# Two modulated mixers: all 31 convolution taps of two channel tiles added on GpSimd, their products made on ScalarE

**Trace summary.** The page is one execution under the profiler, slowest core; times in us unless marked ns, Lnnn a source line. Parts: engine busy times, 40 slices in busy tenths (PEclk is TensorE's granted clock), DMA queues, the critical chain, the costliest instruction groups (busy, mean ns, idle before and its releaser), DMA issues.

```text
span 1750.5 us, 26503 instructions
## 1 busy us (share of the span) xinstructions
PE 1718.0 (98%) x11172; PEld 1544.2 (88%) x11172; DVE 1369.5 (78%) x1851; ACT 960.2 (55%) x1242; POOL 221.5 (13%) x167
## 2 busy tenths in 40 slices
PE   9999999999999999999999999999999999999997
PEld 8888998988888888889888899898888998988886
DVE  7997765798789888787988779878755698787654
ACT  6554455655455544566554467846533578655433
POOL 1000000310120001050000136200001074000000
PEclk9999999999999999999999999999999999999999
DMA  7667542566676666525676554344555444344552
GB/s 288 257 259 260 208 146 95 219 235 258 259 267 264 263 230 252 193 97 216 240 265 247 212 179 157 121 168 161 187 184 190 145 168 139 128 156 181 192 192 72
DMA packets 53240, 348.15 MB, mean 199 GB/s; under 512 B 6769, under 2 KB 10370, under 8 KB 13186
## 3 DMA queue, kind: packets, MB, share of 16 engines
q1 hardware_dynamic: 53122, 346.46, 54.1%
HBM read 345.39 MB, written 1.05 MB: 198 GB/s over the span
## 4 chain that ended last, share of the span: by engine, by line
PE 91%; DVE 4%; ACT 4%; DMA 0%; issue 0%; SPq 0%; ACTq 0%; DVEq 0%
PE bank L951 41%; PE bank L950 21%; PE bank L903 8%; PE bank L905 8%; PE bank L904 8%; ACT wh L1513 1%; DVE wl L2009 1%; ACT xn L1879 1%; PE bank L932 1%; DVE bank L2507 0%; PE bank L1465 0%; DVE x L2640 0%; PE bank L1382 0%; PE bank L1291 0%; DVE rstd L2651 0%; PE bank L1300 0%
## 5 line engine op out<-in xcount | busy, mean ns | idle before, releaser
L2009 DVE TENSOR_TENSOR wl<-raw,wh 128x2048 fp32r<-128x2048 f32 (+1 forms) x277 | 637.0, 2301 | 215.7 <-ACT wh L1513 214.4
L951 PE MATMUL bank<-xx,wh 128*128 128x512 f32 x1920 | 669.9, 393 | 0.0
L1513 ACT ACTIVATE wh<-raw 128x2048 fp32r<-128x2048 f32 (+1 forms) x277 | 522.3, 1886 | 253.3 <-DMA raw<-in_chunks 253.2
L950 PE MATMUL bank<-xx,wl 128*128 128x256 f32 x1920 | 540.7, 282 | 5.0 <-DVE xx L2451 2.8
L951 PEld LDWEIGHTS bank<-xx,wh 128*128 128x128 f32 x1920 | 360.1, 188 | 79.9
L951 PE MATMUL bank<-hx,wh 128*128 128x512 f32 x1216 | 425.0, 394 | 0.0
L950 PEld LDWEIGHTS bank<-xx,wl 128*128 128x128 f32 x1920 | 363.6, 189 | 8.0 <-issue 3.9
L950 PE MATMUL bank<-hx,wl 128*128 128x256 f32 x1216 | 341.3, 281 | 0.0
L903 PE MATMUL bank<-xx,wh 128*128 128x256 f32 x1008 | 291.1, 289 | 3.7 <-DVE xx L2451 2.4
L904 PE MATMUL bank<-xx,wh 128*128 128x256 f32 x1008 | 285.0, 283 | 0.0
L905 PE MATMUL bank<-xx,wl 128*128 128x256 f32 x1008 | 284.9, 283 | 0.0
(11 more groups left out here) (339 smaller groups left out, 1901.8 us busy)
## 6 DMA issues: line engine op xcount, KB each, us to landing
raw<-in_chunks SPq DMA_DIRECT2D x262, 1024.0 KB, 4.8
arena<-in_ada SPq DMA_DIRECT2D x48, 1024.0 KB, 7.0
raw<-in_chunks SPq DMA_DIRECT2D x16, 768.0 KB, 4.3
arena<-in_bias_rows SPq DMA_DIRECT2D x1, 2048.0 KB, 13.5
x<-in_x SPq DMA_DIRECT2D x2, 512.0 KB, 5.9
raw<-in_chunks SPq DMA_DIRECT2D x2, 512.0 KB, 7.2
arena<-in_w_uk SPq DMA_DIRECT2D x1, 1024.0 KB, 4.9
arena<-in_w_uv SPq DMA_DIRECT2D x1, 1024.0 KB, 9.0
```

Of the source, the lines that this page charges most:

```text
L950: pe.matmul(o[:, 0:T], lo_w, halves[:, 0, :], start=start, stop=False, skip_group_check=True)
L951: return pe.matmul(o.rearrange("p (h t) -> p h t", h=2), hi_w, halves, start=False, stop=stop, skip_group_check=True)
L1513: act.activation(wh[:, c % RING, at], raw[:, c % RING, at], ACT.Copy).then_inc(hi_made.sem, 1)
L2009: dve.tensor_tensor(wl[:, c % RING, at], raw[:, c % RING, at], wh[:, c % RING, at].bitcast(F32), ALU.subtract).then_inc(lo_made.sem, 1)
```

**Timings so far.**

| what | value |
|---|---|
| median of 3 runs | 1757.08 us (1751.96 to 1760.22) |
| the profiled execution's own time | 1752.26 us |
| span of its trace | 1750.5 us |
| PE, DVE, ACT, POOL busy | 98%, 78%, 55%, 13% of the span |
| first mixer, gated input made to end of the convolution's layer norm | about 1027 to 1135 us of the span |
| second mixer, the same | about 1400 to 1507 us |

**Task.**

```python
def conformer_conv(glu_in, dw_w, dw_b, ln_g, ln_b, w_pw):
    a, g = jnp.split(glu_in, 2, axis=-1)
    h = a * jax.nn.sigmoid(g)
    h = lax.conv_general_dilated(h, dw_w[:, None, :], window_strides=(1,),
                                 padding=[(CONV_KERNEL - 1, 0)], ...
                                 feature_group_count=CONV_WIDTH) + dw_b
    h = jax.nn.silu(layer_norm(h, ln_g, ln_b))
    return h @ w_pw

def mixer(u, cos, sin, w_in, w_attn_br, dw_w, dw_b, cln_g, cln_b, w_conv_pw, w_out):
    proj = u @ w_in
    ...
    attn = moba_attention(q, k, v)
    y_attn = attn @ w_attn_br
    y_conv = conformer_conv(glu_in, dw_w, dw_b, cln_g, cln_b, w_conv_pw)
    merged = jax.nn.sigmoid(g_attn) * y_attn + jax.nn.sigmoid(g_conv) * y_conv
    return merged @ w_out
```

**Patch.**

`POOL_TAPS` becomes 31: ACT makes the products of taps 1 to 30 of tiles 2 and 3, POOL adds all of them, and DVE's eight tap instructions of these tiles go. `PRODUCTS` places the four additional taps after chunks 10, 11, 12 and 14. PE, before the sums of the layer norm, and DVE, before it subtracts the mean, now wait for POOL's last add.

```diff
-POOL_TAPS = 27
+POOL_TAPS = CONV_K
...
-            conv_made.plan(s, CONV_K * 2 + (CONV_K - POOL_TAPS) * 2)
+            conv_made.plan(s, CONV_K * 2)
...
-    PRODUCTS = {4: 2, 5: 3, 6: 3, 7: 3, 8: 3, 9: 3, 10: 2, 11: 2, 12: 2, 13: 2, 14: 1}
+    PRODUCTS = {4: 2, 5: 3, 6: 3, 7: 3, 8: 3, 9: 3, 10: 3, 11: 3, 12: 3, 13: 2, 14: 2}
...
             pe.wait_ge(conv_made.sem, conv_made.at(s))
+            pe.wait_ge(pool_step.sem, pool_conv[s])
...
-            taps = [(j, ct) for j in range(CONV_K) for ct in range(2)] + [(j, ct) for j in range(POOL_TAPS, CONV_K) for ct in (2, 3)]
+            taps = [(j, ct) for j in range(CONV_K) for ct in range(2)]
...
-                    if ct >= 2:
-                        n = CONV_K * 2 + (j - POOL_TAPS) * 2 + ct - 2
-                        if j == POOL_TAPS:
-                            dve.wait_ge(pool_step.sem, pool_conv[s])
-                        else:
-                            dve.wait_ge(conv_made.sem, conv_made.at(s, n - 1))
-                        dve.scalar_tensor_tensor(out=cacc[:, ct, :], in0=src, scalar=w, in1=cacc[:, ct, :], op0=ALU.mult,
-                                                 op1=ALU.add).then_inc(conv_made.sem, 1)
-                        continue
...
+            dve.wait_ge(pool_step.sem, pool_conv[s])
             dve.wait_ge(cln_pe.sem, cln_pe.at(s, 1))
```

**Estimate beforehand.** PE was taken to bound the kernel, through its few waits in the two mixers. Products 3.1 us plus meetings 0.4 gave 3.5, so 1757.08 + 3.5 = 1760.6 us; range 1752 to 1767.

**Outcome.** Run time stayed within half a per cent, up by 0.23%.

The changed kernel took 1758.1 us (median of 15 runs, 1753.97 to 1763.91); the kernel before took 1753.69 us on the same chip (15 runs, 1749.63 to 1760.22). The medians lie 4.4 us apart; the ratio of the runs is 1.0023, with a 95% interval of 1.0012 to 1.0034, so the change costs about 4.0 us (2.1 to 6.0). The prediction was 3.5 us, and 1760.6 us on the median shown then. The profiled execution took 1754.91 us, its span 1753.2.

The account below looks back on a forecast made before the run.

Parts of the forecast that it names:

- What bounds the kernel: Whole kernel: PE, busy 98% of the span, so a change counts only through PE's few waits in the two mixers.
- DVE's eight taps: DVE's last taps in each mixer: removing 3.3 us is worth nothing, as PE needs the result 3.8 us later.
- ScalarE's products: ACT's four added taps per mixer, 0.80 us each: PE loses 1.60 us in the first mixer, 1.55 in the second.
- The split into two taps on the chain and two hidden: ACT's added taps: those after chunks 10 and 12 cost 0.80 us each, those after 11 and 14 fall in idle time.
- The 0.05 us to spare: Second mixer, output(1): PE doesn't wait there, so 0.05 us is used first and 1.55 of the 1.60 us is lost.
- POOL's four adds and PE's new wait: End of POOL's taps: POOL ends by about 1115, some 7 us before PE's new wait, which is priced at nothing.
- POOL and DVE meet: Adds against normalise(0) and `lo`: one is held up by the other; -1.1 to +1.5 us per mixer, taken as +0.2.
- The ring of four slots: Tap 20's product moves to chunk 10 and needs add 16 done: 0.97 us to spare, so nothing.
- The waits: Signs at PE: transposes(0) waits grow from 0.86 and 1.17 by some 0.8 us, output(1) waits from 0.43 and 0 likewise.
- (1): Rival: PE's waits close up as adds no longer meet normalise(0) and `lo`; 0 to +1 us, about 1757.6; chance 0.20.
- (2): Rival: all meetings of POOL's adds go against DVE; 5.2 us per mixer, 10.4 in all, 1767.5 us; chance 0.10.
- (3): Rival: DVE's last taps set the layer norm's start; 3.3 us per mixer faster, 6.6 in all, 1750.5; chance 0.04.

Follow-up runs that it names:

- experiment 4: Kernel before without DVE's eight tap instructions, nothing in their place, with the changed kernel's two waits for POOL's last add; 1754.88 us against 1752.87, ratio 1.0014.
- experiment 2: Kernel before with two more ScalarE products after each of chunks 10, 11, 12 and 14, into memory nobody reads; 1758.15 us against 1752.87, ratio 1.0031.
- experiment 1: Changed kernel with products moved so that chunks 10 and 12 have no more than before; 1754.08 us against 1752.87 for the kernel before, ratio 1.0007.
- experiment 6: Changed kernel with two taps more than before after chunks 10 and 12 each, plus twelve small matmuls ahead of transposes(0); 1760.94 us against 1754.28, ratio 1.0030.
- experiment 7: Changed kernel with no products after chunk 10, one tap after chunk 12, the rest moved elsewhere; 1750.86 us against 1754.28 for the kernel before, ratio 0.9975.
- experiment 3: Kernel before with four more POOL adds per mixer, behind adds 19, 21, 23 and 26, into memory nobody reads; 1755.13 us against 1752.87, ratio 1.0018.
- experiment 5: Changed kernel with two taps more than before after each of chunks 10 and 12, none elsewhere; 1760.44 us against 1754.28 for the kernel before, ratio 1.0038.

**Why the prediction was right, point by point.**

- **What bounds the kernel.** PE with the few waits of the two mixers: confirmed. Every gain and loss of the mixers above is one of those waits, but for what the clock took after a longer one.
- **DVE's eight taps, worth nothing.** Confirmed by experiment 4 (mixers 59.82 and 59.80), and by DVE's idle time of 5.61 us in the changed kernel.
- **ScalarE's products, 1.60 + 1.55 = 3.1 us.** Measured alone 1.60 + 1.59 = 3.2 (experiment 2), undone by moving them (experiment 1), doubled by doubling them (experiment 6: 3.28 + 3.20). The split into two taps on the chain and two hidden was right as far as the rows show it; no run moves one place alone. In experiment 2 masked(1), behind chunk 10's products, begins 0.81 us later in the mixer, and output(1), behind chunk 12's too, 1.60. The 0.05 us to spare at the second output(1) weren't there: it was already 0.20 us late (experiment 7), so all of the 1.60 counted.
- **POOL's four adds and PE's new wait, nothing.** Confirmed: 12.6 us to spare in place of the predicted 7. I had reckoned both last adds at the long price; the two took 4.05 us together. The prediction's own terms, too, give more than its 7: 1105.53 + 2.4 + 2 x 3.15 = 1114.2, against 1122.9.
- **POOL and DVE meet, +0.2 per mixer.** Mis-sized, within its bounds: the changed kernel shows +0.60 - 0.61 and +0.26 - 0.27, so nothing. I had treated the two waits as independent, each between gone and full. The trace shows one where there was the other: an add that normalise(0) waits for is over when `lo` comes. Experiment 2 shows the same exchange the other way round. Experiment 3, with other starts of the adds, shows +0.38 and +0.40. The Trainium skill (SBUF — State Buffer, "Who interferes with whom") says that a VectorE tensor_scalar in a two-port mode contends with GpSimd, and that whichever of the two issues first holds the ports that they share for its whole instruction while the other is blocked. The 1.93 us of normalise(0) against 0.55 for the next one agree with such a wait; that it runs in that mode no run shows.
- **The ring of four slots, nothing.** Held: the six products after chunk 10 stand as one run of 2.49 us without a gap, as six do elsewhere.
- **The waits.** At transposes(0) I expected 0.86 and 1.17 us to grow by 0.8; they grew by 1.41 and 1.06, since normalise(0)'s own meeting stands there on top (0.60 and 0.26), and `lo` pays it back later. At output(1) the second mixer went from 0 to 0.65 us, near the 0.8 that I had expected; it begins 37.89 us after the mixer's start in place of 36.31, which is the forecast's 1.6. In the first mixer I expected 0.43 to grow, and it went to 0. By the prediction's own text that would mean slack in the chain that I had missed. It doesn't: evacuate(1) ends at 1098.00, and by the second mixer's 37.89 us output(1) would have started at 1098.05. PE, slowed by the clock, came at 1098.88, 0.83 us later than that. The step that was missing is what PE's clock did after the longer wait.
- **The rivals.** The waits didn't close up (1); the meetings didn't all go against DVE, nothing in the changed kernel and 0.4 us per mixer in experiment 3, in place of 3.6 (2); DVE's relief doesn't count (3).

In the profiled execution the total of 4.0 is 3.2 for the products, 0.0 for the meetings and 0.8 for the clock in the first mixer. The forecast's 3.5 was 3.1 and 0.4. So the sum came out near for a reason that is partly chance: a meeting term that wasn't there stood in for a clock term that I hadn't thought of. That the timed 4.0 equals the mixers' 4.0 is chance in part, too: the whole times of the eight experiments lie from 1.2 us below to 2.4 us above what their mixers give.

**What to carry to other kernels.**

Work that moves between engines is to be priced by its place in the chain, not by the engine's share of busy time: ScalarE is 55% busy here, and a product of 0.4 us costs nothing in one place and all of its 0.4 us in another, nine microseconds away (chunk 11 and chunk 10 of the first mixer). If such a move loses time, look at its placement before undoing it, and then ask whether the old work in the same places can be moved too: here that gave 1.9 us per mixer, more than the products of the move had cost (1.6). And where whole times vary by some microseconds, compare a stretch that begins and ends at the same work in both traces; with the same products on the chain and a full clock the mixers repeat to 0.02 us (the kernel before, experiments 1 and 4), the whole runs don't. One profiled execution isn't enough to price such a clock: in another it may fall elsewhere.

**What was unexpected of the hardware.**

A wait of 2.27 us ahead of the transposes was followed by a granted clock of 0.57 on average over 1076 to 1080 us, and one of 2.23 us, at the same place of the second mixer, was not; nor were the 1.75 and 1.78 us of experiment 3. In experiment 5 the clock fell after waits of 2.32 and 0.92 us in the first mixer and after one of 2.26 us in the second (0.74 and 0.53 over the five microseconds shown). With twelve small matmuls in the wait it stayed at 1.00, in both mixers of one execution. It isn't settled what tells the 2.27 from the 2.23; these two came from one execution, and another may fall the other way. The slow stretch cost 1.53 us of PE's time in the first mixer of the changed kernel, and 0.83 of it reached the end, because the rest fell into a wait that would have been there anyway.
